# First query projection of a two-layer decoder kernel: two of its four column blocks computed in narrower pieces of tokens

### What is the reference?

```
def even_mixer(h, w_in, conv_qkv, ...):
    proj = jnp.einsum('bsd,de->bse', h, w_in)
    q, k, v, z, a, b, bg, cg, xin = split_cols(proj, EVEN_IN_SIZES)
    qkv = jax.nn.silu(causal_depthwise_conv(jnp.concatenate([q, k, v], axis=-1), conv_qkv))
    ...
    return jnp.einsum('bse,ed->bsd', mix, w_out)

# per layer 0:  x += even_mixer(rms_norm(x));  x += swiglu(rms_norm(x))
# per layer 1:  x += attention(rms_norm(x));   x += top-2-of-8 swiglu experts(rms_norm(x))
```

### What does the change do?

Two column blocks of the first projection in narrower pieces.

In `project`, for the query unit alone, column block 1 is computed in two pieces of 128 tokens and column block 3 in a piece of 192 and one of 64 tokens. Each piece runs through all 8 `k` with its own first and last matmul of accumulation. Blocks 0 and 2, and all other projections, are as before. Two lines more stand in the file, so every later line number grows by 2. No instruction of another engine is added, removed or moved.

```diff
-                    for k in range(KD):
-                        if u != U_Q and c == 0 and k % 4 == 0:
-                            pe.wait_ge(lo_ready, 2 * u + k // 4 + 1)
-                        if (u, c) == (U_Q, 0) and k % 2 == 0:
-                            pe.wait_ge(*((q_lo, k // 2 + 1) if k < 6 else (lo_ready, 2)))
-                        ins = product(pe, to, wh[:, k, ch], wl[:, k, ch], hThi[:, k, :], hTlo[:, k, :],
-                                      k == 0, k == KD - 1)
+                    cuts = {(U_Q, 1): (0, P, T), (U_Q, 3): (0, T - B64, T)}.get((u, c), (0, T))
+                    for tok in (slice(*cut) for cut in zip(cuts, cuts[1:])):
+                        for k in range(KD):
+                            if u != U_Q and c == 0 and k % 4 == 0:
+                                pe.wait_ge(lo_ready, 2 * u + k // 4 + 1)
+                            if (u, c) == (U_Q, 0) and k % 2 == 0:
+                                pe.wait_ge(*((q_lo, k // 2 + 1) if k < 6 else (lo_ready, 2)))
+                            ins = product(pe, to[:, tok], wh[:, k, ch], wl[:, k, ch], hThi[:, k, tok], hTlo[:, k, tok],
+                                          k == 0, k == KD - 1)
```

### What did one profiled run look like?

The page is one execution under the profiler, slowest core; times in us unless marked ns, Lnnn a source line. Parts: engine busy times, 40 slices in busy tenths (PEclk is TensorE's granted clock), DMA queues, the critical chain, the costliest instruction groups (busy, mean ns, idle before and its releaser), DMA issues.

```text
span 1468.1 us, 19713 instructions
## 1 busy us (share of the span) xinstructions
PE 1448.4 (99%) x7542; PEld 1205.7 (82%) x7542; DVE 1143.0 (78%) x968; ACT 951.2 (65%) x844; POOL 35.6 (2%) x22
## 2 busy tenths in 40 slices
PE   8999999999999999999999999999999999999998
PEld 7998888888886788887888888888888888888886
DVE  6984764454476798978888988888898889898886
ACT  7643543443476766767786777777777777677674
POOL 0000000000000000000000001000000000000000
PEclk9999999999999999999999999999999999999999
DMA  9510665544442499999999999999999999999994
GB/s 349 214 58 10 250 216 213 201 171 145 173 163 83 155 362 371 380 358 369 379 359 397 387 367 375 391 364 369 395 391 362 384 375 362 395 390 375 370 370 170
DMA packets 184384, 439.30 MB, mean 299 GB/s; under 512 B 4880, under 2 KB 6416, under 8 KB 184336
## 3 DMA queue, kind: packets, MB, share of 16 engines
q1 hardware_dynamic: 180496, 426.11, 78.6%
q0 software_dynamic: 2848, 10.49, 2.4%
q10 hardware_dynamic: 992, 2.05, 0.4%
HBM read 432.34 MB, written 6.29 MB: 299 GB/s over the span
## 4 chain that ended last, share of the span: by engine, by line
PE 76%; issue 8%; DMA 8%; DVE 6%; ACT 2%; POOL 0%; DVEq 0%; SPq 0%; POOLq 0%; ACTq 0%
PE ps L268 23%; PE ps L270 23%; PE ps L269 23%; DMA raw<-in_od_moe_w 7%; DVE wlo L257 3%; ACT whi L251 1%; PE ps L446 1%; DMA out<-arena,slot_tok 1%; PE ps L974 1%; PE ps L1171 0%; PE ps L873 0%; PE ps L2079 0%; DVE hTlo L312 0%; DVE small L1401 0%; PE ps L329 0%
## 5 line engine op out<-in xcount | busy, mean ns | idle before, releaser
L257 DVE TENSOR_TENSOR wlo<-raw,whi 128x2048 fp32r<-128x2048 f32 x406 | 906.1, 2273 | 167.3 <-ACT whi L251 165.0
L251 ACT CAST whi<-raw 128x2048 fp32r<-128x2048 f32 x406 | 750.7, 1899 | 222.9 <-DMA raw<-in_od_moe_w 162.3
L268 PE MATMUL ps<-whi,hThi 128*128 128x512 f32 (+1 forms) x1240 | 490.1, 395 | 0.0
L270 PE MATMUL ps<-whi,hTlo 128*128 128x512 f32 (+1 forms) x1240 | 482.8, 389 | 0.0
L269 PE MATMUL ps<-wlo,hThi 128*128 128x512 f32 (+1 forms) x1240 | 482.0, 389 | 0.0
L270 PEld LDWEIGHTS ps<-whi,hTlo 128*128 128x128 f32 x1240 | 233.2, 188 | 49.1
L268 PEld LDWEIGHTS ps<-whi,hThi 128*128 128x128 f32 x1240 | 233.5, 188 | 47.5 <-issue 1.2
L269 PEld LDWEIGHTS ps<-wlo,hThi 128*128 128x128 f32 x1240 | 233.6, 188 | 45.7 <-issue 0.2
L268 PE MATMUL ps<-whi,aThi 128*128 128x512 f32 x560 | 219.4, 392 | 0.5 <-DVE wlo L257 0.5
L270 PE MATMUL ps<-whi,aTlo 128*128 128x512 f32 x560 | 218.5, 390 | 0.0
L269 PE MATMUL ps<-wlo,aThi 128*128 128x512 f32 x560 | 218.1, 389 | 0.0
(11 more groups left out here) (308 smaller groups left out, 783.7 us busy)
## 6 DMA issues: line engine op xcount, KB each, us to landing
raw<-in_od_moe_w SPq DMA_DIRECT2D x168, 2048.0 KB, 9.8
raw<-in_ev_ffn_w SPq DMA_DIRECT2D x21, 2048.0 KB, 7.8
raw<-in_ev_w_in SPq DMA_DIRECT2D x6, 2048.0 KB, 12.8
raw<-in_ev_w_out SPq DMA_DIRECT2D x2, 2048.0 KB, 8.6
raw<-in_od_w_in SPq DMA_DIRECT2D x2, 2048.0 KB, 7.8
raw<-in_od_w_out SPq DMA_DIRECT2D x2, 2048.0 KB, 8.1
raw<-in_ev_w_in SPq DMA_DIRECT2D x2, 1024.0 KB, 8.4
xres<-in_x SPq DMA_DIRECT2D x2, 512.0 KB, 4.6
```

Source lines behind the costliest of these rows:

```text
L251: act.copy(whi[s][:, part], raw[s][:, part]).then_inc(hi_ready, 1)
L257: dve.tensor_tensor(wlo[s][:, part], raw[s][:, part], whi[s][:, part].bitcast(F32), ALU.subtract).then_inc(lo_ready, 1)
L268: pe.matmul(to, lhi, rhi, start=first, stop=False)
L270: return pe.matmul(to, llo, rhi, start=False, stop=last)
```

### How fast was the old version?

| | |
|---|---|
| median of 3 executions | 1467.38 us (1467.17 to 1470.71) |
| the profiled execution | 1469.89 us, span 1468.1 us |
| PE (matmuls) busy | 1448.4 us, 99% of the span, 7542 records |
| PEld (loads of stationary operands) busy | 1205.7 us |
| DVE (VectorE) busy | 1143.0 us |
| ACT (ScalarE) busy | 951.2 us |
| mean granted TensorE clock | 0.997 of full speed |

### What was expected?

TensorE was taken to bound the kernel: 96 narrow matmuls at 0.1145 us make 11.0 us against 5.76 before, +5.2 us passed on whole, 1467.38 + 5.2 = 1472.6 us. Range for 8 in 10: 1469.5 to 1485.0 us.

### Did it help?

Change in run time: +0.41%.

| | before | changed |
|---|---|---|
| median of 21 executions | 1467.38 us (1463.80 to 1474.79) | 1474.11 us (1468.33 to 1480.80) |
| ratio, 95% interval | | 1.0041 (1.0029 to 1.0053) |
| profiled execution, span | 1468.1 us | 1470.6 us |

The changed kernel is slower by 0.41%, that is 6.0 us with an interval of 4.3 to 7.8 us (the two medians by themselves lie 6.7 us apart). The forecast was 1472.6 us, +5.2 us.

A forecast was written before the change was run, and what follows sets the result against it.

The forecast's parts named there:

- The bound: TensorE's queue (PE) sets the end around the changed unit, with no slack between the change and 76 us.
- ScalarE's wait for the queries: Sign to look for: ScalarE's wait for the taking of the queries grows by the whole added time, +5.2 us.
- the sum: Added time of the 96 narrow query matmuls, 11.0 us less 5.76 us: +5.2 us, passed on whole to the end.
- The price of a narrow piece: Each of the 96 narrow query matmuls costs 0.1145 us whatever its width, mostly the load of its stationary operand.
- the bounds 0.109 and 0.120 us: Per narrow matmul: 0.109 us if only the load counts (+4.7 us), 0.120 us if float32r's own cost adds (+5.8 us).
- Rival 1: In the 96 pieces the stationary load is hidden, only moving columns count: +0.6 us, 1468.0 us; chance 0.09.
- Rival 2: In the pieces, float32r under 256 moving columns runs at the plain float32 rate: +16 us, 1483.4 us; chance 0.31.
- Rival 3: Behind the 24 matmuls of 64 columns the clock falls, slowing project(1) by 1.7 us: +6.9 us, 1474.3 us; chance 0.06.
- The row that I set against it: Trace row against a clock fall: after L925, half as dense as a 256-column stream, the granted clock stayed 1.00.
- Rival 4: A load-paced stretch among the experts keeps its own time and absorbs the delay: 1467.4 us; chance 0.07.
- The end: The whole +5.2 us found at 76 us arrives again at the kernel's end: 1472.6 us for the median.
- the forecast's own range: Total added time of +4.7 to +6.2 us with some 1 us of spread: 1471.0 to 1474.5 us.

The follow-up runs named there:

- the kernel of the stationary widths: Changed kernel plus passes behind query block 1 with 128, 96, 64 or 32 stationary columns and few moving ones; no total time given, project(1) 13.10 us instead of 11.61.
- the quarters: Blocks 1 to 3 of the queries each in four pieces of 64 tokens, otherwise the kernel before; median 1516.79 us against 1468.49, ratio 1.0320.
- the halves: Changed kernel with eleven blocks of queries, keys and values in two halves of 128 tokens; median 1493.80 us against 1467.77 for the kernel before, ratio 1.0170.

### Why was the prediction right?

**The bound.** Right. PE's queue sets the end there, and the three waits behind it kept their sizes to 0.1 us. Wrong in one sign that I named: ScalarE's wait for the queries did not grow by the sum. It grew by 1.1 us, and ScalarE now waits 3.9 us for VectorE's gates ahead of it, which costs nothing, since PE waits for neither.

**The price of a narrow piece.** Right in kind, a little high in size. The loads of 128 stationary columns are the floor, as L903 had shown. Of the bounds 0.109 and 0.120 us I took 0.1145 for each; 0.111 to 0.113 was measured, nearer to the lower. All 96 took 5.31 + 2.66 + 2.72 = 10.69 us; less the 5.76 us of before that is +4.9 us, where the sum had +5.2. The floor is the load and not a least time of the matmul: 128 moving columns at the full clock cost 0.060 us with 64 and with 8 stationary columns. The added 0.013 us that 256 and 512 columns show does not come on top of a load.

**Rival 1** (load hidden, +0.6 us) is out: 128 columns cost 0.111 us with 128 stationary columns and 0.060 us with 8. Its figure of the moving columns alone (0.067 us) is near once the load is small. The Trainium skill's 81 ns for a matmul of 128 columns with its load, in TensorE: Matmul & The Clock Gate, Back-to-back issue gap, does not hold for float32r here: the runs show 111 ns. Its LDWEIGHTS rule on the same page gives 107 ns for 128 columns, and the runs show 108 to 113 at the full clock.

**Rival 2** (plain float32 rate, +16 us) had 0.31 and was worth far less: 240, 208 and 16 columns show no step. I gave it so much for lack of a row, and the row for it, 0.22 us for 128 columns, was of another type.

**Rival 3** (the clock) did not happen in the three traces of the changed kernel, but its mechanism is real, and my argument for it was better than I made it. 24 pieces with 16 columns instead of 64 lose 1.5 us by it, close to my 1.7, and 288 with 64 columns lose some 27 us (50.8 less the loads' 23.6). Behind the change's own pieces of 64 it struck once, in the kernel of the stationary widths, for 1.5 us. How often it strikes in the timed executions of the changed kernel is open. The row that I set against it was weak: the 100 to 104 us of rows 10 cover L925 itself and hardly what comes behind it (the trace has 1.00 over 104 to 108 us too). The Trainium skill, in TensorE: Matmul & The Clock Gate, The HAM clock gate, has the lower clock come after the array has idled. That is not the only way down: PE had no gap in the stretches of these falls.

**Rival 4** (absorbed) is out for anything large: 47.0 of 50.8 us (41.6 to 52.4) arrived in the quarters, 25.0 of 27.1 (20.5 to 29.5) in the halves. Both intervals hold the full delay, and neither excludes a return of a few us. For the change's own 5 us the one pair of traces that was at hand first would have said the opposite, by the experts' own spread of 821 to 830 us.

**The end.** Measured 6.0 us (4.3 to 7.8) for a local 4.9: inside the interval. The last 1.1 us is not settled, and that the forecast's own range holds the result owes something to it. A fall of the clock behind the pieces of 64 in some of the executions would give such a sum, and so would the executions' own spread: behind L903 (L905) the lower clock costs between 0 and 3 us in the five traces of the two kernels. No run separates the two.

### What carries over to other kernels?

A matmul stream costs, for each matmul, the larger of its moving columns and the load of its stationary operand: with float32r and 128 stationary columns the two meet near 240 moving columns here, and cutting a wide matmul into narrower ones buys one more load for each. Look at the granted clock after any run of thin matmuls, even where the engine has no gap, since at its lower level everything around them costs nearly double; and look at more than one trace, since one kernel can fall in one execution and not in the next. To see whether a delay of a few us reaches the end of a kernel with a noisy stage, make it ten times larger rather than compare two traces.

### What did the runs show of the hardware?

The load of 128 float32r stationary columns costs 0.108 to 0.113 us at the full clock and 0.213 us at the 1.2 GHz level; 96 columns cost 0.085 and 0.160 us, and 64 columns 0.107 us at the lower level. So it goes with the columns and with the granted clock.

The clock fell without a gap on PE. Behind 24 matmuls of 16 columns (2.6 to 2.8 us) with full-width ones following it was back within some 4 us. With narrow pieces following it was at 0.50 from about 25 to 42 us, while pieces of 208, 48, 32 and then 224 columns followed each other without a gap. In the quarters it was there from about 24 to 81.8 us, the last 5.7 us of them under full-width matmuls. 528 matmuls of 128 columns, 59 us of them, left it at 1.00.

The same instructions did not always end the same way. Behind the 24 pieces of 64 columns the clock stayed at 1.00 in four traces and fell in a fifth, that of the stationary widths. Behind the 32 one-column records of L905 it fell in two of three traces of the changed kernel and stayed at 1.00 up to 103 us in the third.
